# One-hot tables for expert gates: one VectorE comparison per table, the weighting on ScalarE one group ahead

## The chip, the cores and the metric

The kernel runs on one core of one Trainium2 chip. The metric is the device time of one execution in microseconds (us), given as the median of several runs. Five engines work beside each other and wait for one another through semaphores: TensorE (PE), VectorE (DVE), ScalarE (ACT), GpSimd (POOL) and SyncE (SP, which here only starts transfers). Each engine works through its own instructions in the order in which they are written.

## What is computed

Two transformer blocks run over 256 tokens of width 1024. The change lies in the last part, a layer with 16384 experts (128 x 128) of which each token picks 8 heads x 16 = 128, with a softmax weight for each:

```python
hid = jnp.einsum('thkd,td->thk', u[ib], xb)
a = jax.nn.gelu(hid, approximate=False) * gb
return jnp.einsum('thk,thkd->td', a, v[ib])
```

The kernel doesn't gather rows of `u` and `v`. It computes the hidden value of every expert for every token and multiplies by a gate that is zero for the experts that a token did not pick. The gates of one token form a 128 x 128 matrix. It is the product of two one-hot tables over the token's 128 picks: table 1 has, in row p, the weight of pick p at the column of its first key; table 2 has, in row p, a one at the column of its second key.

## The kernel before, in words

Weights come through SyncE in units of 128 x 1024 numbers. ScalarE rounds each unit in two halves (`round_unit`, L1233, reached through `follow`, which works two units ahead), GpSimd subtracts the rounded part to get the rest (`split_unit`, L614), and TensorE multiplies in three passes (`passes`, L672). A product of one unit with all tokens is `feature`: 24 matmuls of 128x256. A rounded half may be overwritten when TensorE has used the half two units earlier; ScalarE waits for that (`halves_used`) ahead of each half.

The 128 units of `u` fall into two parts. The first 80 are multiplied while VectorE picks the experts. The other 48 are multiplied in the stage `peer_build`, beside the making of the gates. That stage has 64 groups of four tokens, and three of four groups also carry one unit. Names in it:

- `one_hots(n)` on VectorE makes the two tables of the four tokens of group n, `OH1` and `OH2`, in one of two buffers. It first waits until TensorE has done group n-2. Table 1 takes one instruction for each token (L2150: compare with the key, multiply by the weight), table 2 one for all four (L2153: compare). `selT` holds keys and weights by token; `iota` (the numbers 0 to 127) lies in a PSUM bank. A name `XN` in the profile is `OH1` or `OH2`, which are views of it.
- `scatter` on TensorE waits for the tables and makes four 128x128 products (L1186; 8 rows in the trace) into one of four PSUM banks, G0 to G3. In groups with n % 4 < 3 a `feature` follows; in group n % 4 = 3 the scatter of the next group follows directly.
- ScalarE copies 48 columns for each token from the bank (L1549), then, in a group with a unit, rounds the two halves of the unit two ahead (L1233), waits until VectorE has scaled the hidden values (`scaled_hid`, L2176) and applies the Gelu to them (L1557).
- `weigh(n)` on VectorE (L2163) multiplies the other 80 columns into the early hidden values and frees the bank. VectorE's order is `one_hots(n)`, `weigh(n-2)`, `scaled_hid(n-2)`.

On ScalarE the loop over groups is unrolled when the program is built; a round of it waits for the scatter and copies, and then runs the two rounds and the Gelu of its unit:

```python
for n in range(BUILD_ITERS * BUILD_GROUPS):
    i, g = n // BUILD_GROUPS, n % BUILD_GROUPS
    act.wait_ge(*full(f"G{n % 4}", n // 4))
...
    if g % 4 < 3:
...
        follow("peer_build", e, i)
        act.wait_ge(*read_out(f"build{c % 3}", c // 3))
        A(stage[:, c % STAGED, :], stage[:, c % STAGED, :], ACT.Gelu).then_inc(ev("staged"), 1)
```

Of the kernel before, what the change touches and what calls it, by code (L numbers as in the profile page):

```python
# [20 lines left out]
ALU = mybir.AluOpType  # L21
ACT = mybir.ActivationFunctionType
# [5 lines left out]
P = 128  # L28
# [29 lines left out]
BUILD_ITERS = 4  # L58
BUILD_UNITS = GATED // BUILD_ITERS
BUILD_GROUPS = S // (4 * BUILD_ITERS)  # L60
# [167 lines left out]
def build(nc, stream, x, vec, row, row2, small_w, kv_w, br_w, key_w, spill, out):  # L228
    ctx = ExitStack()

    def sb(name, shape, dt=F32):
        return ctx.enter_context(nc.sbuf_tensor(name, shape, dt))

    def sem(name):
        return ctx.enter_context(nc.semaphore(name))

    with ctx:
# [35 lines left out]
        selT = sb("selT", [P, 3, S])  # L273
# [94 lines left out]
        OH1 = XN[:, 0, :].rearrange("p (b n k) -> p b n k", b=2, n=4)  # L368
        OH2 = XN[:, 1, :].rearrange("p (b n k) -> p b n k", b=2, n=4)
# [20 lines left out]
        def ev(name):  # L390
            if name not in events:
                events[name] = sem(name)
            return events[name]
# [35 lines left out]
        def before_turn(name, i=0):  # L429

            bank, n, _ = TURNS[name]
            return bank_free[bank], i + n

        def fills(name):
            return bank_full[TURNS[name][0]], 1

        def full(name, i=0):
            bank, _, n = TURNS[name]
            return bank_full[bank], i + (n + 1)

        def frees(name):
            return bank_free[TURNS[name][0]], 1

        def read_out(name, i=0):

            bank, n, _ = TURNS[name]
            return bank_free[bank], i + (n + 1)

        def bank(name):
            return psum[TURNS[name][0]]  # L450
# [188 lines left out]
        def _(pe):  # L639
# [39 lines left out]
            def feature(dst, phase, e, i=0, after=None):  # L679

                for half in range(2):
                    pe.wait_ge(*half_split(phase, e, i, half))
                    for c in range(4):
                        k = 4 * half + c
                        if after is not None and k % 2 == 0:
                            pe.wait_ge(*read_out(f"hT{after}_{k // 2}"))
                        last = passes(dst, weights(phase, e, half, slice(c * P, (c + 1) * P)),
                                      (h_hi[:, k, :], h_lo[:, k, :]), k == 0, k == KC - 1)
                    last.then_inc(halves_used, 1)
# [217 lines left out]
            def spread_scale(n):  # L907

                pe.wait_ge(ev("diag"), LATE_SCALE.index(n) + 1)
                pe.wait_ge(*before_turn(f"rb{n}"))  # L910
                for t in range(NT):
                    last = mm(bank(f"rb{n}")[:, t * P:(t + 1) * P], ones[:], diag[:, t * P:(t + 1) * P],
                              start=True, stop=True)
                last.then_inc(*fills(f"rb{n}"))
# [232 lines left out]
            def experts():  # L1147

                for i in range(2):
                    for q in range(2):  # L1150
                        pe.wait_ge(*before_turn(f"pq{q}", i))
                        for e in range(2):
                            feature(bank(f"pq{q}")[:, e * S:(e + 1) * S], "peer_q", 2 * q + e, i,
                                    6 if i == q == e == 0 else None)
                spread_scale(6)
                for q in range(2):
                    pe.wait_ge(*read_out(f"pq{q}", 1))

                pe.wait_ge(ev("keys_loaded"), 16)
                for j in range(8):  # L1160
                    t, h0, half = j // 4, 4 * (j % 4 // 2), slice(64 * (j % 2), 64 * (j % 2) + 64)
                    pe.wait_ge(*before_turn(f"ps{j}"))
                    for n in range(4):
                        h = h0 + n
                        last = mm(bank(f"ps{j}")[:, n * P:(n + 1) * P], QP[half, h, t * P:(t + 1) * P],
                                  keys[half, h * P:(h + 1) * P], start=True, stop=True)
                    last.then_inc(*fills(f"ps{j}"))

                for phase, at in (("peer_early0", 0), ("peer_early1", PHASES["peer_early0"].iters)):
                    with pe.Fori(0, PHASES[phase].iters) as i:  # L1170
                        for q in range(4):
                            pe.wait_ge(*before_turn(f"early{q}", i + at))
                            feature(bank(f"early{q}")[:, 0:S], phase, q, i)

                for t in range(NT):
                    pe.wait_ge(ev("chosen"), t + 1)
                    pe.wait_ge(*before_turn(f"sel{t}"))
                    transposes(f"sel{t}", [SEL[:, t, w, :] for w in range(3)])

                def scatter(g, i):  # L1180

                    name, turn = f"G{g % 4}", i * (BUILD_GROUPS // 4) + g // 4
                    pe.wait_ge(*before_turn(name, turn))
                    pe.wait_ge(ev("one_hot"), i * BUILD_GROUPS + (g + 1))
                    for n in range(4):
                        last = mm(bank(name)[:, n * P:(n + 1) * P], OH1[:, g % 2, n, :], OH2[:, g % 2, n, :],  # L1186
                                  start=True, stop=True)
                    last.then_inc(*fills(name))

                with pe.Fori(0, BUILD_ITERS) as i:  # L1190
                    for g in range(BUILD_GROUPS):
                        scatter(g, i)
                        if g % 4 < 3:
                            e = 3 * (g // 4) + g % 4
                            pe.wait_ge(*before_turn(f"build{e % 3}", i * (BUILD_UNITS // 3) + e // 3))
                            feature(bank(f"build{e % 3}")[:, 0:S], "peer_build", e, i)

                open_sums(6)

                for phase, at in (("peer_late", 0), ("peer_rest", EARLY)):  # L1200
                    with pe.Fori(0, PHASES[phase].iters) as i:
                        for q in range(4):
                            pe.wait_ge(ev("late_act"), i * 4 + (at + q + 1))
                            rows_product("acc6", phase, q, (A_hi[:, q % 2, :], A_lo[:, q % 2, :]), False, False, i)
# [17 lines left out]
        def _(act):  # L1222
            A = nc.scalar.activation
# [290 lines left out]
            def experts():  # L1514
# [15 lines left out]
                for phase, at in (("peer_early0", GATED), ("peer_early1", GATED + 4 * PHASES["peer_early0"].iters)):  # L1530
# [5 lines left out]
                    if phase == "peer_early0":  # L1536
                        for t in range(NT):
                            act.wait_ge(ev("top_diff"), t + 1)
                            A(TS[:, t, :, :], TS[:, t, :, :], ACT.Exp,
                              scale=stat[:, 6 + t:7 + t]).then_inc(ev("top_exp"), 1)  # L1540
                for t in range(NT):
                    act.wait_ge(*full(f"sel{t}"))
                    A(selT[:, :, t * P:(t + 1) * P], bank(f"sel{t}")[:, 0:3 * P].rearrange("p (w t) -> p w t", w=3),
                      ACT.Copy).then_inc(*frees(f"sel{t}"))

                for n in range(BUILD_ITERS * BUILD_GROUPS):
                    i, g = n // BUILD_GROUPS, n % BUILD_GROUPS
                    act.wait_ge(*full(f"G{n % 4}", n // 4))
                    A(G[:, 0:GATED, 4 * n:4 * n + 4].rearrange("p k t -> p t k"),  # L1549
                      bank(f"G{n % 4}")[:].rearrange("p (t k) -> p t k", t=4)[:, :, 0:GATED],  # L1550
                      ACT.Copy).then_inc(ev("gates_copied"), 1)
                    if g % 4 < 3:
                        e = 3 * (g // 4) + g % 4
                        c = i * BUILD_UNITS + e
# [3 lines that stand above are left out]
# [48 lines left out]
            mixer2()  # L1606
            norm_late(6, "norm2")
            experts()


        @block.vector
        def _(dve):
            V = nc.vector
# [453 lines left out]
            def experts():  # L2067
# [73 lines left out]
                iota = bank("iota")[:, 0:P]  # L2141
                chain(V.tensor_copy(iota, iota128[:]))

                def one_hots(n):

                    if n >= 2:
                        dve.wait_ge(*full(f"G{(n - 2) % 4}", (n - 2) // 4))
                    for k in range(4):
                        tok = 4 * n + k
                        V.tensor_scalar(OH1[:, n % 2, k, :], iota, selT[:, 0, tok:tok + 1],  # L2150
                                        selT[:, 2, tok:tok + 1], ALU.is_equal, ALU.mult)
                    second = selT[:, 1, 4 * n:4 * n + 4]
                    V.tensor_tensor(OH2[:, n % 2, :, :], iota.unsqueeze(1).broadcast_to([P, 4, P]),  # L2153
                                    second.unsqueeze(2).broadcast_to([P, 4, P]),
                                    ALU.is_equal).then_inc(ev("one_hot"), 1)

                def weigh(n):

# [64 lines left out]
                for q in range(4):  # L2223
                    n = EARLY - 4 + q
# [127 lines left out]
```

## Time and profile before

| what | value |
|---|---|
| median of 3 runs | 1902.09 us (1900.14 to 1904.48) |
| the profiled execution, its own time | 1904.33 us |
| its span in the trace | 1902.6 us |
| busy: PE, DVE, ACT, POOL | 93%, 55%, 52%, 56% of the span |
| stage of the 64 groups | from 1346.4 us to 1543.3 us of the span |

A busy share over the whole span mixes stages with different limits, so the rows that matter are those of the stage of the 64 groups: busy time by engine in stretches of it, the chain of work that ended last, and the instructions of each engine in order of time. In the timelines the columns are start, duration, engine, line, operation, tensors and count; what stands in brackets is the time that the engine sat idle ahead of it and what ended that. A row with a count covers instructions that follow one another, from the start of the first to the end of the last; neighbours on an engine overlap, since one starts before the end of the other is recorded.

### The profile page before, as it was taken

The numbers are of one execution on the slowest core, as the hardware profiler recorded it, in microseconds if no ns is written. First come the engines' busy times: TensorE is split into PE (matmuls) and PEld (weight loads), VectorE is DVE, ScalarE is ACT, GpSimd is POOL, SyncE is SP. The second block draws the span as 40 slices with busy tenths as digits, with TensorE's granted clock in tenths as the row PEclk, the third lists the DMA queues.
The fourth block names the chain that finished last, engine by engine and source line by source line (L and its number), as shares of the span: only waits on it lengthen the run. The fifth ranks groups of instructions, "written<-read, shape, count | busy, mean of one in ns | idle before, by whom it ended". The sixth has DMA issues, their size and how long they took to land.

```text
span 1902.6 us, 33896 instructions
## 1 busy us (share of the span) xinstructions
PE 1776.2 (93%) x11624; PEld 1610.7 (85%) x11624; DVE 1049.3 (55%) x2143; ACT 984.2 (52%) x1801; POOL 1063.3 (56%) x828
## 2 busy tenths in 40 slices
PE   5997679999999999998999999997999999999999
PEld 5984568888898888788998998997999988888887
DVE  1556333223565222445352377765799976666776
ACT  2544235444545444555543676675555555555554
POOL 3690047888797888787653787887666620000000
PEclk9996779999999999999998999998999999999999
DMA  3450024555454555453342454453455545555775
GB/s 129 135 187 22 1 76 157 177 176 176 155 187 156 178 174 177 165 166 127 129 160 85 149 183 165 155 184 118 146 166 166 160 159 194 187 191 201 243 238 175
DMA packets 91753, 298.56 MB, mean 157 GB/s; under 512 B 10208, under 2 KB 22640, under 8 KB 91424
## 3 DMA queue, kind: packets, MB, share of 16 engines
q1 hardware_dynamic: 91008, 292.15, 46.5%
q0 software_dynamic: 672, 5.50, 0.8%
q8 instruction: 38, 0.62, 0.1%
q14 instruction: 35, 0.29, 0.1%
HBM read 290.27 MB, written 7.34 MB: 156 GB/s over the span
## 4 chain that ended last, share of the span: by engine, by line
PE 55%; POOL 20%; issue 15%; DVE 6%; ACT 3%; DMA 1%; POOLq 0%; SPq 0%; DVEq 0%; ACTq 0%
PE bank L672 44%; POOL w_lo L614 20%; PE bank L1186 3%; PE bank L646 1%; PE bank L728 1%; DVE arena L1776 1%; PE bank L742 1%; ACT w_hi L1233 1%; PE bank L1127 1%; PE bank L752 1%; DMA ring<-stream 1%; DVE arena L1778 0%; PE bank L861 0%; PE bank L872 0%; DVE arena L1774 0%
## 5 line engine op out<-in xcount | busy, mean ns | idle before, releaser
L614 POOL TENSOR_TENSOR w_lo<-ring,w_hi 128x512 fp32r<-128x512 f32 x802 | 1054.7, 1344 | 468.4 <-ACT w_hi L1233 462.4
L1233 ACT ACTIVATE w_hi<-ring 128x512 fp32r<-128x512 f32 x1058 | 645.5, 629 | 495.3 <-PE bank L672 494.7
L672 PE MATMUL bank<-h_hi,w_hi 128*128 128x256 f32 x2472 | 719.2, 291 | 39.2 <-POOL w_lo L614 30.0
L672 PE MATMUL bank<-h_hi,w_lo 128*128 128x256 f32 x2472 | 704.9, 285 | 0.0
L672 PE MATMUL bank<-h_lo,w_hi 128*128 128x256 f32 x2472 | 704.7, 285 | 0.0
L672 PEld LDWEIGHTS bank<-h_hi,w_hi 128*128 128x128 f32 x2472 | 479.0, 194 | 64.6 <-POOL w_lo L614 54.2
L672 PEld LDWEIGHTS bank<-h_hi,w_lo 128*128 128x128 f32 x2472 | 479.5, 194 | 0.3 <-issue 0.2
L672 PEld LDWEIGHTS bank<-h_lo,w_hi 128*128 128x128 f32 x2472 | 479.0, 194 | 0.0
L672 PE MATMUL bank<-w_hi,A_hi 128*128 128x512 f32 x720 | 281.9, 392 | 3.0 <-DVE A_lo L1868 2.3
L672 PE MATMUL bank<-w_lo,A_hi 128*128 128x512 f32 x720 | 283.3, 393 | 0.0
L672 PE MATMUL bank<-w_hi,A_lo 128*128 128x512 f32 x720 | 280.8, 390 | 0.0
L2195 DVE TENSOR_TENSOR w_lo<-ring,w_hi 128x512 fp32r<-128x512 f32 x256 | 177.0, 692 | 113.2 <-ACT w_hi L1233 112.5
L672 PEld LDWEIGHTS bank<-w_hi,A_hi 128*128 128x128 f32 x720 | 135.4, 188 | 33.7 <-DVE A_lo L1868 3.6
L672 PEld LDWEIGHTS bank<-w_hi,A_lo 128*128 128x128 f32 x720 | 135.2, 188 | 29.3
L672 PEld LDWEIGHTS bank<-w_lo,A_hi 128*128 128x128 f32 x720 | 135.4, 188 | 25.9
L1875 DVE TENSOR_TENSOR XN<-XN,bank 128x256 f32<-128x256 f32 x44 | 18.5, 420 | 239.3 <-PE bank L672 239.2
L2150 DVE TENSOR_SCALAR XN<-bank,selT 128x128 f32<-128x128 f32 x256 | 87.3, 405 | 7.0 <-PE bank L1186 7.0
L1409 ACT ACTIVATE XN<-XN 128x256 f32<-128x256 f32 x44 | 18.4, 417 | 120.0 <-DVE XN L1875 120.0
L2076 DVE TENSOR_TENSOR arena<-tri_and_block,bank 128x256 f32<-128x256 f32 x80 | 33.6, 421 | 81.5 <-PE bank L672 81.2
L1868 DVE TENSOR_TENSOR A_lo<-XN,A_hi 128x256 fp32r<-128x256 f32 x52 | 72.8, 1399 | 1.8
L672 PE MATMUL bank<-w_hi,h_hi 128*128 128x512 f32 (+1 forms) x176 | 67.4, 383 | 4.0 <-POOL w_lo L614 3.4
L1186 PE MATMUL bank<-XN 128*128 128x128 f32 x512 | 65.2, 275 | 3.6 <-DVE XN L2153 3.6
(342 smaller groups left out, 1755.3 us busy)
## 6 DMA issues: line engine op xcount, KB each, us to landing
ring<-stream SPq DMA_DIRECT2D x529, 512.0 KB, 3.3
spill<-mask_parts SPq DMA_DIRECT2D x48, 128.0 KB, 1.7
XN<-spill SPq DMA_DIRECT2D x48, 128.0 KB, 3.4
arena<-branch_w POOLq DMA_DIRECT2D x1, 3072.0 KB, 11.0
X<-x SPq DMA_DIRECT2D x2, 512.0 KB, 4.1
arena<-kv_w POOLq DMA_DIRECT2D x1, 1024.0 KB, 11.1
out<-X SPq DMA_DIRECT2D x4, 256.0 KB, 2.1
arena<-row POOLq DMA_DIRECT2D x1, 512.0 KB, 7.9
```

What stands on the lines that cost most here:

```text
L614: nc.gpsimd.tensor_tensor(w_lo[:, hs, :], ring[:, slot(phase, e), k * HALF:(k + 1) * HALF], w_hi[:, hs, :].bitcast(F32), ALU.subtract) \
L646: last = nc.tensor.transpose(bank(name)[:, q * P:(q + 1) * P], v, ident[:])
L672: last = mm(dst, a, b, start=start and n == 0, stop=stop and n == 2, skip_group_check=True)
L728: last = mm(bank(f"{name}_s{i}_{bk}")[:, at:at + w], q, k, start=True, stop=True)
L742: last = mm(bank(f"{name}_o{i - 2}")[:, 0:64], pt[:, i % 2, j * P:(j + 1) * P], v[j], start=(j == 0), stop=(j == len(v) - 1))
L752: last = mm(bank("small")[:, t * NSMALL:(t + 1) * NSMALL], h[:, k, t * P:(t + 1) * P].bitcast(F32), smallw[:, k, :], start=(k == 0 and n = ...
L1186: last = mm(bank(name)[:, n * P:(n + 1) * P], OH1[:, g % 2, n, :], OH2[:, g % 2, n, :], start=True, stop=True)
L1233: A(w_hi[:, half_slot(phase, e, k), :], ring[:, slot(phase, e), k * HALF:(k + 1) * HALF], ACT.Copy).then_inc(rounded, 1)
L1868: V.tensor_tensor(A_lo[:, q % 2, :], PR[:, q % 2, :], A_hi[:, q % 2, :].bitcast(F32), ALU.subtract).then_inc(ev(event), 1)
L2076: V.tensor_tensor(chunk(GATED + u), RB6[:], bank(f"early{u % 4}")[:, 0:S], ALU.mult).then_inc(*frees(f"early{u % 4}"))
L2150: V.tensor_scalar(OH1[:, n % 2, k, :], iota, selT[:, 0, tok:tok + 1], selT[:, 2, tok:tok + 1], ALU.is_equal, ALU.mult)
L2195: V.tensor_tensor(w_lo[:, hs, :], ring[:, slot(phase, e), k * HALF:(k + 1) * HALF], w_hi[:, hs, :].bitcast(F32), ALU.subtract) \
```

## The change

Table 1 is now made like table 2: one comparison on VectorE for all four tokens (L2162 of the changed kernel, executed once for each table), and each of the two signals on its own. The multiplication by the weight leaves VectorE. ScalarE does it, in place, with a new function `weight(n)`: it waits for table 1 of group n and runs four copies of 128x128 with the token's weights as a scale (L1552), then signals `hot_weighted`. `weight(0)` runs ahead of the loop and `weight(n + 1)` is the first thing in round n of it. TensorE's `scatter` waits for both tables and for the weighting.

```diff
-                    pe.wait_ge(ev("one_hot"), i * BUILD_GROUPS + (g + 1))
+                    pe.wait_ge(ev("one_hot"), i * (2 * BUILD_GROUPS) + (2 * g + 2))
+                    pe.wait_ge(ev("hot_weighted"), i * BUILD_GROUPS + (g + 1))
...
+                def weight(n):
+
+                    act.wait_ge(ev("one_hot"), 2 * n + 1)
+                    for k in range(4):
+                        tok = 4 * n + k
+                        ins = A(OH1[:, n % 2, k, :], OH1[:, n % 2, k, :], ACT.Copy, scale=selT[:, 2, tok:tok + 1])
+                    ins.then_inc(ev("hot_weighted"), 1)
+
+                weight(0)
                 for n in range(BUILD_ITERS * BUILD_GROUPS):
                     i, g = n // BUILD_GROUPS, n % BUILD_GROUPS
+                    if n + 1 < BUILD_ITERS * BUILD_GROUPS:
+                        weight(n + 1)
                     act.wait_ge(*full(f"G{n % 4}", n // 4))
...
-                    for k in range(4):
-                        tok = 4 * n + k
-                        V.tensor_scalar(OH1[:, n % 2, k, :], iota, selT[:, 0, tok:tok + 1],
-                                        selT[:, 2, tok:tok + 1], ALU.is_equal, ALU.mult)
-                    second = selT[:, 1, 4 * n:4 * n + 4]
-                    V.tensor_tensor(OH2[:, n % 2, :, :], iota.unsqueeze(1).broadcast_to([P, 4, P]),
-                                    second.unsqueeze(2).broadcast_to([P, 4, P]),
-                                    ALU.is_equal).then_inc(ev("one_hot"), 1)
+                    for hot, k in ((OH1, 0), (OH2, 1)):
+                        picked = selT[:, k, 4 * n:4 * n + 4]
+                        V.tensor_tensor(hot[:, n % 2, :, :], iota.unsqueeze(1).broadcast_to([P, 4, P]),
+                                        picked.unsqueeze(2).broadcast_to([P, 4, P]),
+                                        ALU.is_equal).then_inc(ev("one_hot"), 1)
```

ScalarE before, from the Gelu of group 1 to the copies of groups 3 and 4 (`mask_parts` is the staged hidden value, `arena` the gates, `bank6_free` the signal of `scaled_hid` of group 2):

```order
L1557 ACTIVATE mask_parts<-mask_parts 128x256 [waits bank5_free]
L1549 ACTIVATE arena<-bank 128x4x48 [waits bank3_full]
L1233 ACTIVATE w_hi<-ring 128x512 [waits halves_used,unit_in_slot1]
L1233 ACTIVATE w_hi<-ring 128x512 [waits halves_used]
L1557 ACTIVATE mask_parts<-mask_parts 128x256 [waits bank6_free]
L1549 ACTIVATE arena<-bank 128x4x48 [waits bank7_full]
L1549 ACTIVATE arena<-bank 128x4x48 [waits bank0_full]
```

The same stretch now, with the weighting of groups 3 and 4 in it (`XN` is `OH1`):

```order
L1569 ACTIVATE mask_parts<-mask_parts 128x256 [waits bank5_free]
L1552 ACTIVATE XN<-XN,selT 128x128 [waits one_hot]
L1552 ACTIVATE XN<-XN,selT 128x128 x3
L1561 ACTIVATE arena<-bank 128x4x48 [waits bank3_full]
L1234 ACTIVATE w_hi<-ring 128x512 [waits halves_used,unit_in_slot1]
L1234 ACTIVATE w_hi<-ring 128x512 [waits halves_used]
L1569 ACTIVATE mask_parts<-mask_parts 128x256 [waits bank6_free]
L1552 ACTIVATE XN<-XN,selT 128x128 [waits one_hot]
L1552 ACTIVATE XN<-XN,selT 128x128 x3
L1561 ACTIVATE arena<-bank 128x4x48 [waits bank7_full]
```

The weighting of group 4 stands behind the two rounds and the Gelu of group 2, and ahead of the copy of group 3.

TensorE, as a difference, at the scatters of groups 3 and 4:

```order
 L1184 REGISTER_ALU
-L1186 MATMUL bank<-XN 128x128 x4
+L1185 REGISTER_ALU
+L1187 MATMUL bank<-XN 128x128 x4
 L1183 REGISTER_ALU
 L1184 REGISTER_ALU
-L1186 MATMUL bank<-XN 128x128 x4
-L1195 REGISTER_ALU
+L1185 REGISTER_ALU
+L1187 MATMUL bank<-XN 128x128 x4
+L1196 REGISTER_ALU
```

Nothing moved on TensorE; each scatter has one register instruction and one wait more, and those of groups 3 and 4 still stand directly behind one another.

## Rows read from the trace of the kernel before

**Rows 1.** Windows view: us, PE, PEld, DVE, ACT, POOL, PEclk, DMA share, GB/s.
```profile
1400.00:1450.00 50.00, 50.00 (x429) 50.00 (x429) 48.41 (x113) 26.64 (x53) 31.96 (x25) 1.00 0.50 163
```

**Rows 2.** Chain that ended last, in order of time (start, us, what).
```profile
1347.56 4.36 PE bank L672 x24
...
1359.46 1.79 PE bank L1186 x16
...
1420.43 1.79 PE bank L1186 x16
1422.21 2.87 PE bank L672 x24
1425.09 0.89 PE bank L1186 x8
...
1432.62 1.79 PE bank L1186 x16
...
1530.17 1.79 PE bank L1186 x16
```

**Rows 3.** Timeline of PE: the first scatter, scatters 23 and 24, and later ones.
```profile
1346.41 1.16 PE L1186 MATMUL bank<-XN 128*128 128x128 f32 x8 [3.56 <-DVE XN L2153]
1347.32 0.36 PE L672 MATMUL bank<-h_hi,w_hi 128*128 128x256 f32 x1
...
1420.26 1.95 PE L1186 MATMUL bank<-XN 128*128 128x128 f32 x16
...
1424.92 1.06 PE L1186 MATMUL bank<-XN 128*128 128x128 f32 x8
1425.74 0.36 PE L672 MATMUL bank<-h_hi,w_hi 128*128 128x256 f32 x1
1425.94 0.28 PE L672 MATMUL bank<-h_hi,w_lo 128*128 128x256 f32 x1
1426.06 0.28 PE L672 MATMUL bank<-h_lo,w_hi 128*128 128x256 f32 x1
```

**Rows 4.** Timeline of ACT, from the rounding beside scatter 23 on.
```profile
1420.46 0.63 ACT L1233 ACTIVATE w_hi<-ring 128x512 fp32r<-128x512 f32 x1 [0.75 <-PE bank L672]
1421.00 0.42 ACT L1557 ACTIVATE mask_parts<-mask_parts 128x256 f32<-128x256 f32 x1
1421.36 0.51 ACT L1549 ACTIVATE arena<-bank 128x192 f32<-128x192 f32 x1
...
1427.20 0.42 ACT L1557 ACTIVATE mask_parts<-mask_parts 128x256 f32<-128x256 f32 x1 [1.44 <-DVE mask_parts L2176]
1427.52 0.49 ACT L1549 ACTIVATE arena<-bank 128x192 f32<-128x192 f32 x1
```

**Rows 5.** Timeline of DVE: the first tables, later `scaled_hid` and new tables.
```profile
1344.39 1.36 DVE L2150 TENSOR_SCALAR XN<-bank,selT 128x128 f32<-128x128 f32 x4
1345.67 0.68 DVE L2153 TENSOR_TENSOR XN<-bank,selT 128x512 f32<-128x512 f32 x1
...
1420.55 0.42 DVE L2176 TENSOR_TENSOR mask_parts<-tri_and_block,bank 128x256 f32<-128x256 f32 x1
1421.36 1.37 DVE L2150 TENSOR_SCALAR XN<-bank,selT 128x128 f32<-128x128 f32 x4 [0.39 <-PE bank L1186]
1422.65 0.68 DVE L2153 TENSOR_TENSOR XN<-bank,selT 128x512 f32<-128x512 f32 x1
1423.24 0.90 DVE L2163 TENSOR_TENSOR arena<-arena,bank 128x320 f32<-128x320 f32 x1
```

**Rows 6.** Groups by form: ACT on 128x128 (busy us, mean ns).
```profile
L1296 ACT ACTIVATE arena<-bank 128x128 f32<-128x128 f32 x8 | 2.1, 258 | 0.2 <-PE bank L646 0.2
...
L1539 ACT ACTIVATE arena<-arena,stat 128x128 f32<-128x128 f32 x2 | 0.8, 402 | 4.0 <-DVE arena L2108 3.9
```

**Rows 7.** Windows view of two stretches with gaps on PE.
```profile
1340.00:1350.00 10.00, 6.44 (x48) 6.20 (x47) 6.33 (x17) 3.34 (x8) 4.13 (x4) 0.89 0.49 157
820.00:860.00 40.00, 37.24 (x286) 35.66 (x285) 10.70 (x16) 21.46 (x37) 30.93 (x26) 1.00 0.55 176
```

## The prediction

> **What bounds the kernel now.** I read the stage of the 64 groups alone, since the change touches nothing outside it. First the busy times of a stretch of it [rows 1]: TensorE is busy for 50.00 of 50 us at a granted clock of 1.00, VectorE for 48.41, ScalarE for 26.64, GpSimd for 31.96. Two engines look full, so busy time alone doesn't say which one sets the pace. The chain that ended last does [rows 2]: from 1347.56 on it is TensorE and nothing else, scatter after unit after scatter. One turn of four groups is 1.79 (two scatters back to back) + 2.87 + 0.89 + 2.87 + 0.89 + 2.87 = 12.18 us, and 1432.62 - 1420.43 = 12.19, so there is no gap in a turn. VectorE, in contrast, waits once in each turn for TensorE: 0.39 us ahead of its new tables at 1421.36 [rows 5]. TensorE is the bound, VectorE is close behind it, and ScalarE has room by busy time. The place to look at is the pair of scatters without a unit between them, 1420.43 to 1422.21: it occurs 15 times, from 1359.46 to 1530.17 [rows 2].
>
> **What the change removes.** On VectorE the four instructions of table 1 take from 1421.36 to 1422.65, the next start, so 1.29 us; the one comparison of table 2 takes 1422.65 to 1423.24, so 0.59 [rows 5]. Table 1 now costs a second such comparison. That is 0.70 us less for each group, 64 x 0.70 = 44.8 us of VectorE. None of it is on the path: TensorE hides it, as VectorE already waits for TensorE. I count it as 0.
>
> **What it adds on ScalarE.** Four copies of 128x128 for each group, from SBUF to SBUF, with a scale for each partition. The trace of before has no such copy. The nearest rows are [rows 6]: 0.258 us for a plain copy of 128x128 out of PSUM, and 0.402 us for an instruction of that size with a scale for each partition, arena to arena. I take 0.402, which shares source, size and the scale. Neighbours overlap: a Gelu of 0.42 us starts at 1427.20 and the next instruction at 1427.52 [rows 4], so 0.32 from start to start, 0.10 less than its length. Four copies then take 3 x 0.30 + 0.40 = 1.30 us. At the lower end it is 3 x 0.16 + 0.26 = 0.74 us; at the upper end, with no overlap at all, 4 x 0.40 = 1.60 us.
>
> By the Trainium skill, page "ScalarE: Activation LUTs", section "What ACT_TABLE_LOAD costs", such a copy would take about 0.386 us with one pointer operand and neighbours overlap by about 0.093; as an estimate the four take 1.27 us, and the sum below would be 23.5 us. No row of this trace has the same instruction. The same page, section "Rules for kernel authors", wants multiplications on VectorE rather than on ScalarE, so it speaks against the move.
>
> **Where they stand, and who waits.** ScalarE works in order. The weighting of group n+1 stands first in round n of its loop, so it comes behind everything of round n-1: the two rounds and the Gelu of that round's unit. In three of four cases that does no harm: between the end of unit n-1 and scatter n+1 TensorE still has scatter n and unit n, 0.89 + 2.87 = 3.76 us [rows 2]. In the fourth case, n % 4 = 3, there is no unit n, and scatter n+1 follows 0.89 us behind. I work this through at groups 22 to 24. Unit 22 ends at 1420.43 [rows 2]. Only then can ScalarE round the second half of the unit two ahead, since that half's buffer was in use: it starts at 1420.46 after 0.75 us of idling for TensorE; the Gelu follows at 1421.00 [rows 4] (`scaled_hid`, 1420.55 to 1420.97, is in time [rows 5]). The next instruction can start 0.32 later, at 1421.32. Today that is the copy of group 23, at 1421.36. Now it is the weighting of group 24, whose table VectorE has had ready for long, and it ends at 1421.32 + 1.30 = 1422.62. With 0.04 us for the signal (1346.35, the end of the first table 2 [rows 5], to about 1346.4 [rows 3]) scatter 24 can start at 1422.66. Today it starts 0.89 behind scatter 23, at 1420.26 + 0.89 = 1421.15 [rows 3]. **TensorE stalls for 1.51 us.** A scatter that starts behind a wait also runs a little longer: 1346.41 to 1347.32, so 0.91 us, against 0.82 us (1424.92 to 1425.74) in a full stream [rows 3]. That makes 1.51 + 0.09 = 1.60 us for each pair.
>
> Queued behind the weighting on ScalarE are the copy of group 23, for which `weigh` on VectorE waits, and the rounds for the unit two ahead, for which GpSimd waits. GpSimd has 18 of 50 us free [rows 1], and TensorE is late itself by then, so these cost 0. A second cost could arise in the turn: after group 20 or 24, today's Gelu starts only at 1427.20, 2.11 us behind the end of its unit at 1425.09 [rows 2, 4], since VectorE is late with `scaled_hid`. The weighting behind it would then end at 2.11 + 0.32 + 1.30 = 3.73, and scatter 26 wants it at 3.60 (0.89 + 2.87, less the 0.16 us by which a scatter starts ahead of the recorded end of the work before it). But VectorE has 0.70 us less to do per group, so that Gelu should come earlier. I count 0.
>
> **Start, waits and sum.** At the start of the stage TensorE waits for the first tables; 1344.39 to 1346.35 [rows 5]. Now: table 1 at 1344.39 + 0.68 = 1345.07, the signal 0.04, four copies 1.30, so 1346.41; the difference is +0.06 us, which I count as 0 (-0.5 to +0.4 by the ends above). Each of 64 scatters has one wait more on TensorE. Inside a stream a wait shows nothing; at a unit's start, behind its waits, the first step is 0.20 instead of 0.12 us (1425.74, 1425.94, 1426.06 [rows 3]). So one more wait costs between 0 and 0.08, up to 5.1 us in all; I take 0, since the pair has the same waits today and the chain shows no gap at its first scatter. The last weighting lies two rounds ahead of the stage's end, and the stage behind it is TensorE's again, so a stall comes out at the end in full and is not made up. Sum: 15 x 1.60 = **24.0 us slower**. The profiled execution took 1904.33 us with a span of 1902.6; it would become 1928.3. The median lies 2.2 below it, so the forecast is 1902.1 + 24.0 = **1926.1 us**.
>
> With the bounds of the copies: 15 x (1.60 - 0.56) - 0.5 = 15.1, and 15 x (1.60 + 0.30) + 0.4 + 5.1 = 34.0, so 1917 to 1936.
>
> **Rival 1, the clock falls in the gaps (slower still).** After the gap of 3.56 us ahead of the first scatter, the first unit takes 4.36 instead of 2.87 us [rows 2, 3], and the granted clock from 1340 to 1350 us is 0.89 [rows 7]. That costs 1.49 us. If each of the 15 new gaps did the same, 15 x 1.49 = 22.4 us come on top: 1948.5 us. Against it: from 820 to 860 us TensorE is idle for 2.76 of 40 us and the granted clock is 1.00 [rows 7]. The new gaps are near 1.3 of 13.8 us, somewhat more. The Trainium skill, page "TensorE: Matmul & The Clock Gate", section "A second HAM failure mode: psum-queue depth-cycling", holds that short idle times between groups of matmuls can make the clock swing between its two levels; that would be this rival, and the rows at 820 us don't show it.
>
> **Rival 2, the weighting is hidden (no change).** If the four copies finished ahead of the second scatter of the pair, nothing would be left on the path, and the kernel would come out at 1902.1 us, give or take the start. ScalarE's 23 of 50 idle us speak for it. It decides at 1421.15 - 0.04 = 1421.11: the copies must end by then, so they would have to begin before 1419.8, and the rounding at 1420.46 and the Gelu stand ahead of them in the program. Even copies that took no time would leave 1421.32 + 0.04 - 1421.15 + 0.09 = 0.30 us for each pair, 4.5 us in all. So this needs a ScalarE that does not keep its order, or a Gelu that is not held by that rounding.
>
> **Rival 3, a second late scatter in each turn.** If that Gelu after group 24 stays as late as today, scatter 26 waits 3.73 + 0.04 - 3.60 + 0.09 = 0.26 us too: 16 x 0.26 = 4 us more, 1930 us, inside the range.
>
> **Chances.** Forecast as worked out 0.80, rival 3 0.08, rival 1 0.07, rival 2 0.05. The range 1917 to 1936 holds the first two but for sizes that I have misjudged. A measurement of this kernel can tell about 0.2% (4 us) from no change. Faster by more than that 0.01, within it 0.04, slower 0.95.
>
> **What the profile after would show.** The rows of 16 scatter matmuls on TensorE break into 8 and 8, with 1.1 to 1.4 us of idle time ahead of the second (part of the stall is covered by the recorded end of the matmul before) put down to ScalarE's L1552, and no such idle time ahead of the other scatters. A turn becomes 13.8 instead of 12.19 us; TensorE is busy for some 45 of 50 us and VectorE for about 33 (48.41 of 50 is 11.8 in a turn; less 2.8 it is 9.0 of 13.8). The four copies take 1.3 us, right behind a Gelu. Wrong would be: a turn still at 12.2 us (rival 2), units of 4 us and a clock below 1.00 (rival 1), waits ahead of scatters behind units (rival 3), or four copies that take under 0.8 or over 1.6 us, which would move the sum by 15 times the difference.

## The result, and the profile after

The changed kernel takes 1926.26 us (median of 4 runs, 1924.03 to 1930.5). The kernel before, run beside it, took 1902.06 us (4 runs, 1900.14 to 1904.48). The ratio is 1.0129, with a 95% interval of 1.0106 to 1.0152: slower by 24.2 us, where 24.0 were forecast. The profiled execution of the changed kernel took 1924.03 us with a span of 1921.9.

The busy times of the same stretch of the stage as in [rows 1], kernel after (us, PE, PEld, DVE, ACT, POOL, granted clock, DMA share, GB/s):

```profile
1400.00:1450.00 50.00, 46.09 (x389) 45.52 (x388) 35.90 (x56) 38.18 (x105) 28.20 (x22) 1.00 0.42 142
```

VectorE went from 48.41 to 35.90 of 50 us and ScalarE from 26.64 to 38.18. The work moved as meant. But TensorE, the engine that sets the pace, is no longer full: 46.09 instead of 50.00. (Two other stretches of 50 us in this stage have 44.79; it depends on how many gaps fall into the stretch.) The granted clock stays at 1.00.

The chain that ended last, kernel after, at the start of the stage and for one turn of four groups (start, us, what); it answers to [rows 2]:

```profile
1340.30 0.70 DVE XN L2162
...
1341.02 1.29 ACT XN L1552 x4
...
1342.35 1.16 PE bank L1187 x8
1343.51 4.37 PE bank L672 x24
...
1435.07 2.89 PE bank L672 x24
...
1437.98 0.63 ACT w_hi L1234
1438.61 0.31 ACT mask_parts L1569
1438.92 1.18 ACT XN L1552 x4
1440.10 0.04 issue
```

Before, this chain was TensorE alone from the first scatter on. Now, once in each turn, it leaves TensorE and runs through ScalarE: the rounding of half a unit (0.63), a Gelu (0.31), four copies (1.18), the signal (0.04), and back to TensorE; each of these pieces runs from the recorded end of the one before it. That is the order of the prediction, piece by piece. The beginning of the stage is also as worked out: one comparison and four copies now stand where four comparisons and one stood.

TensorE's timeline, kernel after, around two of the pairs of scatters (brackets: idle time ahead, and what ended it):

```profile
1437.78 1.06 PE L1187 MATMUL bank<-XN 128*128 128x128 f32 x8
...
1440.15 1.16 PE L1187 MATMUL bank<-XN 128*128 128x128 f32 x8 [1.31 <-ACT XN L1552]
1441.06 0.36 PE L672 MATMUL bank<-h_hi,w_hi 128*128 128x256 f32 x1
...
1453.90 1.16 PE L1187 MATMUL bank<-XN 128*128 128x128 f32 x8 [1.30 <-ACT XN L1552]
```

The row of 16 scatter matmuls in [rows 3] has broken into 8 and 8, and the second 8 wait for L1552. From one waiting scatter to the next are 1453.90 - 1440.15 = 13.75 us (13.76 over several turns), where a turn took 12.19. That is 1.57 us for each of 15 pairs, 23.6 us in all.

ScalarE's timeline at that pair, kernel after, which answers to [rows 4]:

```profile
1437.98 0.63 ACT L1234 ACTIVATE w_hi<-ring 128x512 fp32r<-128x512 f32 x1 [0.74 <-PE bank L672]
1438.52 0.40 ACT L1569 ACTIVATE mask_parts<-mask_parts 128x256 f32<-128x256 f32 x1
1438.83 1.27 ACT L1552 ACTIVATE XN<-XN,selT 128x128 f32<-128x128 f32 x4
1440.00 0.48 ACT L1561 ACTIVATE arena<-bank 128x192 f32<-128x192 f32 x1
```

ScalarE idles 0.74 us for TensorE ahead of the rounding, as in [rows 4], and only then can it do the Gelu, the weighting for group n+1 and the copy. It was idle there while work for the engine that bounds the kernel lay ready behind the waiting instruction. VectorE's timeline shows that the tables had long been there; kernel after:

```profile
1435.11 1.29 DVE L2162 TENSOR_TENSOR XN<-bank,selT 128x512 f32<-128x512 f32 x2 [0.47 <-PE bank L1187]
...
1438.88 1.29 DVE L2162 TENSOR_TENSOR XN<-bank,selT 128x512 f32<-128x512 f32 x2 [0.47 <-PE bank L1187]
```

The tables that ScalarE weights from 1438.83 on are those of the first row, finished at 1436.40, 2.43 us earlier. The row at 1438.88 makes the next ones. Two tables take 1.29 us, where five instructions took 1.97 in [rows 5] (1421.36 to 1423.33), and VectorE now has idle time ahead of each row shown.

Two groups of the page (busy us, mean ns, idle time just before and what ended it) and the waits of the stage, kernel after:

```profile
L1187 PE MATMUL bank<-XN 128*128 128x128 f32 x512 | 69.2, 278 | 23.1 <-ACT XN L1552 23.1
L1552 ACT ACTIVATE XN<-XN,selT 128x128 f32<-128x128 f32 x256 | 80.5, 386 | 1.2 <-DVE XN L2162 1.2
```
```profile
PE bank L1187 <- ACT XN L1552: 19.5, 15, 1.3
```

TensorE waits for the weighting 15 times in the stage, 19.5 us in all and 1.3 at most. The 23.1 us of the page include the wait at the stage's start, where table, copies and what comes ahead of them are on the path in any case. ScalarE, the waited-for engine, waited only 1.2 us for the tables themselves. So the delay isn't a late input; it is ScalarE's own order.

### The profile page after: what moved, and what is told of

It is laid out like the page before. It is cut to its first block, busy times and chain, and to the rows that moved or that the text cites. A ratio compares the mean times of both kernels' runs of the same rounds, so it can differ in the third digit from the quotient of the medians.

```text
span 1921.9 us, 34024 instructions
## 1 busy us (share of the span) xinstructions
PE 1775.3 (92%) x11624; PEld 1607.9 (84%) x11624; DVE 1017.0 (53%) x1951; ACT 1050.0 (55%) x2057; POOL 1062.4 (55%) x828
## 4 chain that ended last, share of the span: by engine, by line
PE 53%; POOL 21%; issue 13%; DVE 6%; ACT 4%; DMA 0%; POOLq 0%; SPq 0%; DVEq 0%; ACTq 0%
PE bank L672 44%; POOL w_lo L614 21%; PE bank L1187 2%; PE bank L646 1%; ACT w_hi L1234 1%; PE bank L728 1%; DVE arena L1788 1%; ACT XN L1552 1%; PE bank L742 1%; PE bank L1127 1%; PE bank L752 1%; DVE arena L1790 0%; DMA ring<-stream 0%; PE bank L861 0%; PE bank L872 0%
## 5 line engine op out<-in xcount | busy, mean ns | idle before, releaser
L2162 DVE TENSOR_TENSOR XN<-bank,selT 128x512 f32<-128x512 f32 x128 | 82.3, 686 | 22.5 <-PE bank L1187 22.4
L1187 PE MATMUL bank<-XN 128*128 128x128 f32 x512 | 69.2, 278 | 23.1 <-ACT XN L1552 23.1
L1187 PEld LDWEIGHTS bank<-XN 128*128 128x128 f32 x512 | 62.6, 192 | 26.2 <-ACT XN L1552 26.2
L1552 ACT ACTIVATE XN<-XN,selT 128x128 f32<-128x128 f32 x256 | 80.5, 386 | 1.2 <-DVE XN L2162 1.2
```

Of the source, the lines that this page charges most:

```text
L1552: ins = A(OH1[:, n % 2, k, :], OH1[:, n % 2, k, :], ACT.Copy, scale=selT[:, 2, tok:tok + 1])
L2162: V.tensor_tensor(hot[:, n % 2, :, :], iota.unsqueeze(1).broadcast_to([P, 4, P]), picked.unsqueeze(2).broadcast_to([P, 4, P]), ALU.is_equa ...
```

## The experiments

All medians stand beside runs of the kernel before on the same chip.

**The weighting of the pair's second group moved, nothing else (e1).** On ScalarE the copies for groups n % 4 = 0 go from behind the Gelu to ahead of the two roundings, in the round before. The number of instructions stays the same.

```diff
-                    if n + 1 < BUILD_ITERS * BUILD_GROUPS:
+                    if n + 1 < BUILD_ITERS * BUILD_GROUPS and g % 4 != 3:
                         weight(n + 1)
...
+                    if g % 4 == 2 and n + 2 < BUILD_ITERS * BUILD_GROUPS:
+                        weight(n + 2)
                     if g % 4 < 3:
```

> The changed kernel with one thing moved on ScalarE: in round n with n % 4 = 2 the weighting of group n+2 (second scatter of the pair) stands ahead of the two rounds and the Gelu of that round, instead of behind them. All work and all waits stay. My theory (the weighting of these 15 groups stands behind a rounding that can only start when the unit ahead ends) expects the stall of 1.56 us per pair gone, a turn of 12.2 us again and the time of before, 1902 us (1898 to 1906). Rival A (the 256 copies cost what they occupy of ScalarE, or delay the rounding for GpSimd, wherever they stand) expects 1926. Rival B (the second wait on every scatter costs) expects 1926 too.

Measured: 1903.88 us (10 runs, 1902.22 to 1905.01) beside 1903.24, ratio 0.9998 (0.9989 to 1.0008). The whole loss is gone. Windows, then ScalarE's timeline at a pair, then TensorE's, of this kernel:

```profile
1400.00:1450.00 50.00, 50.00 (x428) 50.00 (x428) 39.96 (x63) 43.01 (x118) 31.60 (x25) 1.00 0.47 162
```
```profile
1431.27 0.50 ACT L1561 ACTIVATE arena<-bank 128x192 f32<-128x192 f32 x1
1431.57 1.24 ACT L1552 ACTIVATE XN<-XN,selT 128x128 f32<-128x128 f32 x4
1432.71 1.14 ACT L1234 ACTIVATE w_hi<-ring 128x512 fp32r<-128x512 f32 x2
1433.75 0.40 ACT L1571 ACTIVATE mask_parts<-mask_parts 128x256 f32<-128x256 f32 x1
```
```profile
1432.82 1.95 PE L1187 MATMUL bank<-XN 128*128 128x128 f32 x16
```

The copies now run at 1431.57 while TensorE works on the unit, so ScalarE's wait for the buffer is filled with them, and the two roundings follow back to back. ScalarE is busier (43.01 of 50 us) than in the changed kernel (38.18), and TensorE is full again. What cost 24 us was the place in the order and not the load on ScalarE. It also shows what the gain on VectorE is worth: 39.96 of 50 instead of 48.41, and the time is that of before.

**ScalarE weights only those groups (e2), or all but those (e3).** The other groups go back to one compare-and-multiply for each token on VectorE, as before. The core of e2 (e3 has `n % 4 == 0` and `g % 4 != 0` in these places):

```diff
-                    pe.wait_ge(ev("hot_weighted"), i * BUILD_GROUPS + (g + 1))
+                    if g % 4 == 0:
+                        pe.wait_ge(ev("hot_weighted"), i * (BUILD_GROUPS // 4) + (g // 4 + 1))
...
                 def weight(n):
+                    if n % 4 != 0:
+                        return
...
+                    if n % 4 != 0:
+                        for k in range(4):
+                            tok = 4 * n + k
+                            ins = V.tensor_scalar(OH1[:, n % 2, k, :], iota, selT[:, 0, tok:tok + 1],
+                                                  selT[:, 2, tok:tok + 1], ALU.is_equal, ALU.mult)
```

> ScalarE weights only the groups n % 4 = 0; the other 48 groups make table 1 on VectorE with compare and multiply, as before. A quarter of the copies is left. My theory expects the whole loss all the same: 15 x 1.56 = 23.5, so 1926 us (1921 to 1931), perhaps some more where a fuller VectorE makes the Gelu ahead of the weighting later. Rival A expects a quarter of the loss, 6 us, so 1908.

> The complement: ScalarE weights the 48 groups with n % 4 = 1, 2, 3 and VectorE makes the 16 tables of groups n % 4 = 0 with compare and multiply. Three quarters of the copies are left. My theory expects no loss: 1902 us (1898 to 1907). Rival A expects three quarters of it, 18 us, so 1920.

Measured: e2 1927.93 us (4 runs, 1926.78 to 1928.07), ratio 1.0126 (1.0102 to 1.0149); e3 1904.39 us (10 runs, 1902.38 to 1910.26), ratio 1.0004 (0.9992 to 1.0016), both beside 1903.24. A quarter of the copies makes the whole loss, the other three quarters none of it. Windows and a pair of TensorE's timeline in e2, then the windows of e3:

```profile
1400.00:1450.00 50.00, 44.79 (x375) 44.03 (x374) 42.23 (x91) 28.39 (x64) 27.37 (x22) 1.00 0.41 140
```
```profile
1429.45 1.16 PE L1188 MATMUL bank<-XN 128*128 128x128 f32 x8 [1.30 <-ACT XN L1555]
```
```profile
1400.00:1450.00 50.00, 50.00 (x429) 50.00 (x428) 42.22 (x75) 39.62 (x101) 31.52 (x25) 1.00 0.50 166
```

In e2 ScalarE is no busier than in the kernel before, within 2 us of 50 (28.39 against 26.64), and TensorE still stands 1.30 us at each pair, for the same line of ScalarE. In e3 ScalarE is busy for 39.62 of 50 us and TensorE is full; behind the start of the stage it waits for no table.

**No weighting at all (e4).** `weight` and TensorE's wait for it are taken out of the changed kernel.

> Both tables made by one VectorE comparison each, as in the changed kernel, and the weighting by the token's weights left out altogether (so each pick counts with weight 1), with its wait on TensorE. It shows what the VectorE part alone is worth. My theory (TensorE sets the pace, VectorE's 45 us are hidden) expects the time of before less the 0.7 us at the start of the stage: 1901 us (1897 to 1905). If VectorE, 97% busy before, held TensorE back after all, it would be faster by up to 45 us, 1857.

Measured: 1901.72 us (10 runs, 1899.95 to 1905.01) beside 1903.24, ratio 0.9992 (0.9981 to 1.0003). This is the changed VectorE alone, and it bounds what the lighter VectorE could ever bring here: 1.5 us by the medians, which the interval doesn't tell from nothing (it reaches from 3.6 us faster to 0.6 slower). The 44.8 us that VectorE saves were right to be counted as 0.

**The weighting twice, in all 64 groups (e5).** A second set of four copies with a scale of ones, which waits for the first.

```diff
                     ins.then_inc(ev("hot_weighted"), 1)
+                    act.wait_ge(ev("hot_weighted"), 2 * n + 1)
+                    for k in range(4):
+                        ins = A(OH1[:, n % 2, k, :], OH1[:, n % 2, k, :], ACT.Copy, scale=ones[:, 0:1])
+                    ins.then_inc(ev("hot_weighted"), 1)
```

> The changed kernel with the copies of every group run twice: a second set of four copies, with a scale of one, waits for the first and signals TensorE in its place. Adds about 1.3 us of ScalarE to each of the 64 groups (1.17 for four copies plus the wait between the sets). My theory expects the pairs to lose those 1.3 us in full, and some 0.4 us more since the first rounding of the unit ahead slips past the end of that unit: 15 x (1.56 + 1.3 + 0.4) = 49 us; the other groups have 3.6 us between the end of a unit and their scatter and use up nearly all of it, so 0 to 0.4 us each for 32 of them: 0 to 12. That is 1951 to 1963 us. Rival A (each copy costs what it occupies) expects 24 + 64 x 1.3 = 107 us, 2009. The gaps ahead of the second scatter would be near 3 us; if the granted clock falls in them (rival 1 of the prediction), up to 15 x 1.49 = 22 us come on top and the units behind the pairs take over 4 us.

Measured: 2008.54 us (4 runs, 2008.26 to 2008.96) beside 1904.05, ratio 1.0548 (1.0532 to 1.0564). The upper end of my theory's range, 1963, was missed by 46 us, and by 23 with the 22 us that it allowed for a fallen clock. The time is the one that rival A gave, so I looked whether rival A is right here, with ScalarE's load as the bound. Windows of this kernel, then one round of the chain that ended last, from Gelu to Gelu, and `weigh` of that round from VectorE's timeline:

```profile
1400.00:1450.00 50.00, 38.25 (x262) 37.38 (x263) 25.13 (x40) 39.99 (x117) 19.66 (x16) 0.83 0.30 101
```
```profile
1453.85 0.42 ACT mask_parts L1573
1454.27 1.18 ACT XN L1552 x4
...
1455.78 0.97 ACT XN L1556 x3
1456.75 0.39 ACT arena L1565
...
1457.29 0.73 issue
1458.02 0.42 DVE mask_parts L2189
...
1458.46 0.42 ACT mask_parts L1573
```
```profile
1457.23 0.87 DVE L2176 TENSOR_TENSOR arena<-arena,bank 128x320 f32<-128x320 f32 x1 [2.22 <-ACT arena L1565]
```

The 0.73 us called issue in the chain lie inside `weigh`, which VectorE has to do ahead of `scaled_hid`. ScalarE is busy for 39.99 of 50 us, so it isn't full, and e1 ran at 43.01 without loss. What bounds is a round trip that I had left out: Gelu, both sets of copies, the copy out of the bank (L1565), `weigh` (L2176) and then `scaled_hid` (L2189) on VectorE, and only then the next Gelu, since `scaled_hid` stands behind `weigh` on VectorE and `weigh` waits for the copy. That takes 1458.46 - 1453.85 = 4.61 us, and TensorE needs 0.89 + 2.87 = 3.76 us for a group with its unit. In the changed kernel itself the second set of copies isn't there, and the trip fits. On top of it the granted clock in this stretch fell to 0.83. Two causes at once, so I made two more runs to take them apart.

**The weighting twice only in the groups n % 4 = 0 (e7), or only in the others (e8).** Both have the lines of e5 under `if n % 4 == 0:` or `if n % 4 != 0:`, with the wait on TensorE to match.

> The changed kernel with the copies run twice (the second set with a scale of one, behind a wait for the first) in the 16 groups n % 4 = 0 alone. My theory: at a pair nothing else stands in the way on ScalarE, so the stall grows by just the added 1.3 us, 1.56 to 2.86, and 15 x 1.3 = 19.5 us come on top of 1926: 1945 us (1942 to 1950). If the granted clock falls in gaps of 2.6 us, as it did behind the gaps of 3.5 us of the kernel with all groups doubled, up to 15 x 1.5 = 22 us more: 1968. Rival A (each copy costs what it occupies, wherever it stands) expects the same 16 x 1.3 = 21 us here and is told apart by the next run.

Measured for e7: 1965.09 us (4 runs, 1963.09 to 1969.24) beside 1904.6, ratio 1.0323 (1.0304 to 1.0342). TensorE's timeline at the second scatters of three pairs late in the stage, then the units behind two of them in the chain, and the windows of this kernel, the last two around these two units:

```profile
1543.39 1.16 PE L1187 MATMUL bank<-XN 128*128 128x128 f32 x8 [2.61 <-ACT XN L1557]
...
1558.45 1.57 PE L1187 MATMUL bank<-XN 128*128 128x128 f32 x8 [2.61 <-ACT XN L1557]
...
1575.06 1.16 PE L1187 MATMUL bank<-XN 128*128 128x128 f32 x8 [2.61 <-ACT XN L1557]
```
```profile
1544.55 2.87 PE bank L672 x24
...
1560.02 4.00 PE bank L672 x24
```
```profile
1400.00:1450.00 50.00, 42.17 (x322) 41.60 (x321) 30.11 (x46) 36.42 (x100) 23.07 (x18) 0.91 0.35 119
1543.00:1548.00 5.00, 4.61 (x39) 4.61 (x40) 3.31 (x5) 3.35 (x11) 1.22 (x1) 1.00 0.28 97
1558.00:1564.00 6.00, 5.55 (x34) 5.55 (x35) 2.93 (x4) 2.97 (x9) 0.62 (x1) 0.72 0.24 83
```

The gap at each pair is 2.61 instead of 1.30 us, so twice the copies cost twice. The turn from 1543.39 takes 15.06 us: 13.76 plus 1.30, with a first unit of 2.87. The next one has the same gap and takes 16.61: the scatter behind the gap took 1.57 instead of 1.16, and the unit behind it 4.00 instead of 2.87, so 1.54 us more. The granted clock is 1.00 around the first of these units and 0.72 around the second; over 1400 to 1450 us it is 0.91. Most turns are of the second kind: in the chain the units behind 11 of the 15 gaps take 3.9 to 4.4 us, those behind the other four 2.87. From its first scatter to the first matmul behind it, the stage takes 260.2 us, 36.3 more than the 223.9 of the changed kernel. The copies explain 15 x 1.30 = 19.5 of them, and the low clock 11 x 1.54 = 16.9; together that is 36.4. So the expectation's figure of 1945 was missed, and the 1965 lie near its case with the falling clock (up to 1968).

> The complement: the copies run twice in the 48 groups n % 4 = 1, 2, 3 alone. The kernel with all groups doubled showed a round trip that my expectation there had left out: Gelu, copies, copy out of PSUM on ScalarE, then weigh and scaled_hid on VectorE, then the next Gelu, 4.63 us for a round, where TensorE needs 3.77. Theory with that round trip: two rounds of a turn (n % 4 = 1 and 2) run on it, each 0.86 us late, so 16 x 1.7 = 28 us on top of 1926: 1954 us (1945 to 1962). Theory without it (only the time between the end of a unit and its scatter counts): 0 to 12 us, 1926 to 1938. Rival A: 48 x 1.3 = 62 us, 1988.

Measured for e8: 1980.29 us (4 runs, 1978.68 to 1980.73) beside 1904.6, ratio 1.0397 (1.0379 to 1.0414). TensorE's timeline at the second scatters of pairs, and the units behind them in the chain, in this kernel:

```profile
1432.75 1.16 PE L1187 MATMUL bank<-XN 128*128 128x128 f32 x8 [2.15 <-ACT XN L1552]
...
1449.73 1.16 PE L1187 MATMUL bank<-XN 128*128 128x128 f32 x8 [2.15 <-ACT XN L1552]
...
1465.25 2.08 PE L1187 MATMUL bank<-XN 128*128 128x128 f32 x8 [2.16 <-ACT XN L1552]
```
```profile
1433.90 4.37 PE bank L672 x24
...
1450.89 2.88 PE bank L672 x24
```

These groups have a unit each, so TensorE has 3.76 us of its own work while ScalarE does their copies; and yet this kernel is 75.7 us slower than the kernel before beside it, where the changed kernel was 24.2 us slower: 51.5 us for the doubled copies. The turn from 1449.73 to 1465.25, with a unit of 2.88, takes 15.52 us. That is 1.76 more than the 13.76 of the changed kernel, close to what the round trip gave for this run (two groups of a turn in which 4.61 us stand against 3.76, so 1.7). The trip itself is in this run's chain too: one Gelu starts at 1358.54 and the next at 1363.15, 4.61 us later, with the copies, the copy out of the bank, `weigh` and `scaled_hid` in between. The turn from 1432.75 to 1449.73 has a unit of 4.37 and takes 16.98, 1.46 more; the granted clock is 1.00 from 1449.5 to 1454 us and 0.72 from 1432.5 to 1438.5. The other turns in the stage lie near 17.0. So this run has both causes, and my figure of 1954 had only the first; the pure load of ScalarE, 1988, wasn't met either.

**The start of the stage (e6), on the kernel before.** The wait of 3.56 us ahead of the first scatter, and the slow first unit behind it [rows 2, 3], are there in both kernels. Here two of the 20 rounds of early units are placed behind the transposes that `selT` comes from, so that TensorE has work while ScalarE and VectorE make the first tables; and the first two `one_hots` stand ahead of the scaling of the last early units.

```diff
-    out += [("peer_early0", EARLY // 4 - 4, 4), ("peer_early1", 4, 4), ("peer_build", BUILD_ITERS, BUILD_UNITS),
+    out += [("peer_early0", 17, 4), ("peer_early1", 1, 4), ("peer_early2", 2, 4), ("peer_build", BUILD_ITERS, BUILD_UNITS),
...
-                for t in range(NT):
-                    pe.wait_ge(ev("chosen"), t + 1)
-                    pe.wait_ge(*before_turn(f"sel{t}"))
-                    transposes(f"sel{t}", [SEL[:, t, w, :] for w in range(3)])
+                    if phase == "peer_early1":
+                        for t in range(NT):
+                            pe.wait_ge(ev("chosen"), t + 1)
+                            pe.wait_ge(*before_turn(f"sel{t}"))
+                            transposes(f"sel{t}", [SEL[:, t, w, :] for w in range(3)])
...
+                one_hots(0)
+                one_hots(1)
+                scaled_early(EARLY)
                 for n in range(S // 4):
-                    one_hots(n)
                     if n >= 2:
+                        one_hots(n)
                         weigh(n - 2)
```

> The kernel before, without the change, with the same idea applied to another place where an engine stands behind something that isn't ready: the exponentials of the gates (ScalarE) wait one turn of four early units longer, so that ScalarE finds their input ready; the picks are transposed and copied 8 early units ahead of the stage instead of right ahead of it, and the tables of groups 0 and 1 are made beside the last early units. Before, TensorE idles 3.56 us ahead of the first scatter, and the first unit behind it takes 4.36 instead of 2.87 us. If that start is what it seems, 3.6 + 1.5 = 5 us go, and up to 6 us more if ScalarE's 3.9 us of waiting at the exponential delays the roundings of units: 1891 to 1898 us. If the early units are held by VectorE's picking instead, and the start alone goes, 1897. If the early transposes hold TensorE up in their new place, nothing is gained: 1902.

Measured: 1898.75 us (7 runs, 1895.96 to 1900.76) beside 1904.05, ratio 0.9971 (0.9960 to 0.9983): 5.3 us faster than the kernel before, and the fastest of all kernels run here. The chain that ended last in this kernel, around the first scatter:

```profile
1318.92 0.66 PE bank L646 x6
1319.57 23.02 PE bank L672 x192
1342.60 0.89 PE bank L1186 x8
1343.49 2.87 PE bank L672 x24
```

192 matmuls, eight units, run between the transposes and the first scatter, with no gap, and the first unit takes 2.87 instead of 4.36 us. The gap of 3.56 us and the 1.49 us of slow unit make 5.05 of the 5.3 us. The part of this edit that moved the softmax's exponential brought nothing that shows: TensorE's waits for the rest of a unit are as long as they were, 20.1 us in 8 waits over the part ahead of the stage, and 20.0 us in 9 in the kernel before. The further 6 us that the expectation held possible did not come.

## Why the prediction was right

**What bounds.** TensorE, with VectorE close behind and off the path. e4 confirms it: 9 us less of VectorE in each 50 (38.97 busy in that kernel) and no measurable gain.

**The copies.** 1.30 us were taken for four, from a row of 0.402 us with a scale and a step of 0.30; the row after has 1.27 us, with a mean of 0.386 for one. The Trainium skill, page "ScalarE: Activation LUTs", section "What ACT_TABLE_LOAD costs", gave an estimate of 1.27 us by its prices; the trace agrees. The other end that I kept, 0.74 us from the plain copy out of PSUM, was far off.

**The stall.** 1.60 us for a pair were worked out, 1.57 measured (13.76 - 12.19). The idle time on TensorE is recorded as 1.30 to 1.31. Of the rest, 0.17 us are the part of the stall that the recorded end of the scatter ahead covers (1.06 recorded, 0.89 to the next start in a full stream), and 0.09 the longer scatter behind the wait (1440.15 to 1441.06, so 0.91 against 0.82). 15 pairs give 23.6 us, and the medians differ by 24.2. The two spans differ by only 19.3. The stage itself became 23.5 us longer, from its first scatter to the first matmul behind it (200.4 before, 223.9 after), but it began 4.1 us earlier in the profiled execution of the changed kernel, in stages that the change doesn't touch. One pair of spans would have misled by 5 us; the stage and the medians agree.

**The terms counted as 0.** The copies of the three groups with a unit cost nothing that shows (e3: 1904.39 beside 1903.24). The copy and the roundings that queue behind the weighting cost nothing that shows. The added wait on TensorE costs nothing that shows (e1 has it 64 times, and its ratio is 0.9998). From the first table to the first scatter the start takes 2.05 us (1340.30 to 1342.35) where it took 2.02: 0.03 longer, where 0.06 were worked out, and too little to see in a median.

**The rivals.** Rival 2, the hidden weighting, is e1: the price is indeed nothing if the copies stand ahead of the roundings, and the prediction named those as what keeps it from happening. Rival 3 did not come: TensorE's waits for the weighting in the stage are 15, one for each pair, so no scatter behind a unit is among them. Rival 1, the falling clock, did not come at gaps of 1.30 us in a turn of 13.8: the granted clock is 1.00 in each stretch of 50 us from 1350 us on. (The slow first unit of the stage, 4.37 us, is there as before.) It came in e7, with gaps of 2.61 us, in 11 of 15 turns, with about the price that was put to it, 1.49 us for a turn. The Trainium skill, page "TensorE: Matmul & The Clock Gate", section "A second HAM failure mode: psum-queue depth-cycling", holds that short idle times between groups of matmuls can make the clock swing; the changed kernel doesn't show it, e7 and e8 do. That the clock held in the changed kernel was in part luck: the row of [rows 7] on which the chance of 0.07 rested has no gap as long as 1.30 us. Its longest, in the kernel before, is

```profile
841.48 0.39 PE L672 MATMUL bank<-h_hi,w_hi 128*128 128x256 f32 x1 [1.17 <-POOL w_lo L614]
```

and nothing in the profile of before told what gaps between 1.17 us and the 3.56 us of the first scatter would do.

**What was off.** VectorE's share: 33 of 50 us were expected, 35.90 came. The saving of 0.70 us for each group was taken from start to start, between instructions that overlapped in a full stream. In the changed kernel VectorE waits between them (0.47 us ahead of each of the rows shown), so each has more of its recorded length to itself: the two tables of [rows 5] overlapped what came before and behind them, those of the kernel after stand alone with 1.29 us. That fits the rows, but no run was made to show that it is all of the difference; it didn't matter for the time. And the round trip between ScalarE and VectorE isn't in the prediction. It is harmless there, but it was the first thing to break in e5 and e8, and a second set of copies was enough.

## What to carry to other kernels

On an engine that works in order, work that the bounding engine waits for must not stand behind an instruction that itself waits for the bounding engine; look for the one place in a turn where the cover between them is shortest, and place it for that (here the same copies cost 24 us or nothing, by where they stood). Relief of an engine that isn't the bound was worth nothing here by itself (44.8 us of VectorE, e4), and idle time on the engine that takes over the work is no proof of room: ask when that idle time lies and what is queued behind it. When an engine gets more work, follow also the loops that go through it and back, since such a round trip can become the bound while each of its engines still shows idle time, as in e5.

## What the runs showed of the hardware

The granted clock held with a gap of 1.30 us in each turn and fell in most turns with one of 2.15 or 2.61. In the stage of the changed kernel and of e2 TensorE stood for 1.30 us in each turn of 13.8, and in the stretches shown the granted clock was 1.00, the higher of the two levels (2.4 GHz). In e7 it stood for 2.61 us in a turn of 15 to 16.6 and was granted 0.91 over a stretch of 50 us. A unit that was slowed ran at both levels in turn: in the one behind the scatter of 1558.45 a matmul starts every 0.21 us up to 1562.38 and every 0.12 us after that. In e8, with 2.15 us ahead of the second scatter of a pair and some 0.6 us ahead of one more scatter in the turn, 14 of 15 gaps have a slowed unit behind them (3.4 to 4.4 us instead of 2.87 in the chain).

The loss isn't scattered at random. In e7 the units behind the 15 gaps come as three slow ones (3.9, 4.2 to 4.3, 4.4 us) and one of 2.87, three times over, and then as two slow ones and one of 2.87; in e8 the one turn that kept the clock (from 1449.73) stands between five and nine that lost it. Nor did the longer gap lose more turns: 11 of 15 with 2.61 us, 14 of 15 with 2.15. Why some turns keep the clock and others don't stays open; no run here was made to tell. What is shown is the price: a gap that has grown from 1.30 to 2.61 us costs its 1.31 us and, behind 11 of 15 gaps, about 1.5 us more.
